# Keys of the samples by row tiles of 32 partitions, with latents turned in 32x32 blocks by VectorE

**Profiler page.** One profiled execution on the slowest core, in us unless ns is written; L12 is line 12 of the kernel. 1 busy time (PEld: TensorE's weight loads), 2 busy tenths in 40 slices (PEclk: granted clock), 3 DMA queues, 4 the chain that ended last, 5 costly groups with the idle time before them and its releaser, 6 DMA issues.

```text
span 1343.0 us, 22139 instructions
## 1 busy us (share of the span) xinstructions
PE 1278.3 (95%) x6876; PEld 1059.5 (79%) x6876; DVE 601.4 (45%) x1329; ACT 429.1 (32%) x1031; POOL 241.4 (18%) x442
## 2 busy tenths in 40 slices
PE   7999999799999999999999999988998999999897
PEld 6876877688788888877888867766787888888685
DVE  2252125445555555562223601435374555555612
ACT  2221125124344444431013212422443444444300
POOL 1110041001132233300111102400102333321010
PEclk9999899899999999998999989989998999999999
DMA  6665332236155555502467544303452444444142
GB/s 216 171 217 152 138 111 66 81 94 221 52 174 168 172 172 172 172 17 94 142 198 212 182 161 124 100 23 112 147 183 86 162 156 160 155 161 154 33 130 91
DMA packets 91032, 185.73 MB, mean 138 GB/s; under 512 B 16635, under 2 KB 52260, under 8 KB 86966
## 3 DMA queue, kind: packets, MB, share of 16 engines
q1 hardware_dynamic: 60710, 104.48, 23.4%
q0 software_dynamic: 25632, 71.85, 17.8%
q10 hardware_dynamic: 4608, 8.39, 1.7%
HBM read 170.74 MB, written 13.93 MB: 138 GB/s over the span
## 4 chain that ended last, share of the span: by engine, by line
PE 83%; issue 5%; DVE 4%; DMA 3%; SPq 1%; ACT 1%; POOLq 1%; DVEq 1%; POOL 0%; ACTq 0%; PEldq 0%
PE ps L659 25%; PE ps L559 22%; PE ps L1001 9%; PE ps L646 4%; PE ps L677 2%; PE ps L752 2%; PE ps L760 2%; PE ps L593 2%; PE ps L798 1%; DMA ring<-in_weights 1%; DMA states<-in_mlC 1%; PE ps L585 1%; PE ps L637 1%; PE ps L874 1%; SPq L311 1%
## 5 line engine op out<-in xcount | busy, mean ns | idle before, releaser
L659 PE MATMUL ps<-wk,scr 128*128 128x258 f32 x2048 | 470.6, 383 | 0.0
L659 PEld LDWEIGHTS ps<-wk,scr 128*128 128x128 f32 x2048 | 381.1, 191 | 53.7 <-issue 3.3
L559 PE MATMUL ps<-uT,ring 128*128 128x264 f32 (+1 forms) x1344 | 308.7, 393 | 1.9 <-DVE uT L1477 0.9
L559 PEld LDWEIGHTS ps<-uT,ring 128*128 128x128 f32 (+1 forms) x1344 | 249.2, 191 | 54.2 <-issue 8.1
L1331 DVE TENSOR_REDUCE ssq<-scr 128x4 f32<-128x512 f32 x256 | 170.9, 682 | 163.0 <-ACT scr L1071 162.3
L454 POOL DMA_DIRECT2D ring<-in_weights x122 | 65.3, 536 | 631.6 <-PE ps L559 378.2
L1071 ACT ACTIVATE scr<-ps 128x512 f32<-128x512 f32 x256 | 151.7, 593 | 2.3 <-DVE ssq L1331 2.3
L502 POOL DMA_DIRECT2D kr<-in_krope x256 | 135.0, 528 | 88.6 <-issue 75.7
L1068 ACT ACTIVATE raws<-ps 128x4 f32<-128x4 f32 x256 | 44.2, 173 | 292.1 <-PE ps L659 292.1
L1001 PE MATMUL ps<-pt,ring 128*128 128x264 f32 x512 | 119.0, 396 | 4.4 <-DVEq L1786 4.4
L1001 PEld LDWEIGHTS ps<-pt,ring 128*128 128x128 f32 x512 | 99.8, 196 | 22.3 <-DVEq L1786 4.7
(11 more groups left out here) (325 smaller groups left out, 1255.7 us busy)
## 6 DMA issues: line engine op xcount, KB each, us to landing
ring<-in_weights POOLq DMA_DIRECT2D x120, 512.0 KB, 4.1
lat<-in_lat SPq DMA_DIRECT2D x256, 128.0 KB, 3.2
rows<-rowscr SPq DMA_DIRECT2D x16, 1024.0 KB, 7.5
lat<-in_weights SPq DMA_DIRECT2D x8, 1024.0 KB, 4.9
kr<-in_krope POOLq DMA_DIRECT2D x256, 32.0 KB, 2.1
uT<-in_memv SPq DMA_DIRECT2D x16, 512.0 KB, 5.5
uT<-in_memk SPq DMA_DIRECT2D x16, 512.0 KB, 5.9
states<-in_ssm SPq DMA_DIRECT2D x16, 256.0 KB, 4.0
```

What stands on the lines that cost most here:

```text
L559: last = mm(ps[part, bank, 0:T], w[:, k, 0:ROPE] if m == KR else w[:, k, :], u3[:, k, :], start=k == 0, stop=k == KT - 1)
L659: last = mm(ps[:, 1 + 2 * (j % 2) + half, 0:258], latT[:, g % 2, q, c, :], wk[:, 2 * c + half, at:at + 258], start=c == 0, stop=c == 1)
```

**Timings so far.**

| what | before |
|---|---|
| median of 3 runs | 1343.51 us (1340.79 to 1344.08) |
| profiled execution | span 1343.0 us |
| TensorE busy, weight loads busy | 1278.3 us (95%), 1059.5 us (79%) |
| VectorE, ScalarE, GpSimd busy | 601.4 us (45%), 429.1 us (32%), 241.4 us (18%) |
| key products (L659) | 2048 records, 470.6 us |
| turns of latents on TensorE (L646) | 512 records, 83.0 us |
| chain of waits | PE 83%, issue 5%, DVE 4%, DMA 3% |

**Task.**

```python
k_nope = rms_norm(jnp.einsum('bkr,rhd->bkhd', all_lat, lp['w_uk']), lp['kn_nope_g'])
s = (jnp.einsum('bqhd,bkhd->bhqk', qn, k_nope)
     + jnp.einsum('bqhr,bkr->bhqk', qr, k_rope)).astype(jnp.float32) * scale
p = jax.nn.softmax(s, axis=-1).astype(lat.dtype)
ctx = jnp.einsum('bqhk,bkc->bqhc', p, lat)
```

**Patch.** The latents are turned on VectorE in 32x32 blocks, straight from SBUF to SBUF, four instructions per sample of 1024 columns each; the turned latents stand in what was `ring`. A block transpose leaves each group of 32 latents of a page on its own quadrant of partitions by the page, so four pages lie on four quadrants, and a key tile is a sum of eight products of 32 rows. The key weights are loaded into every quadrant (`wkw`, 12 transfers a layer, with room for the folded query at both ends). TensorE goes through 64 steps per sample, each with one product on every quadrant, quadrants two steps apart; the 32 key tiles of a sample go round seven banks, together with one bank for the rotary scores, which VectorE turns too. Latents get a third buffer, the loops over samples are unrolled, and the first two chunks of output weights are loaded only after the keys.

```diff
+KEY_BANKS, SKEW = 7, 2
+STEPS = 8 * 2 * PAGES // 4
+ROTARY_AT, ROTARY_ENTRY = (15, 18), 8
...
-            def turn(l, b, u, g):
-
-                pe.wait_ge(*t_sb(l, 8 * b + g))
-                for q in range(2):
-                    for c in range(2):
-                        last = nc.tensor.transpose(ps[:, 0, (2 * q + c) * P:(2 * q + c + 1) * P],
-                                                   latb[u][:, 2 * g + q, c * P:(c + 1) * P], ident)
-                last.then_inc(t_mm.sem, 1)
-
-            def keys(l, b, u, g):
-
-                pe.wait_ge(*t_sb(l, 8 * b + (g + 1)))
...
-                            last = mm(ps[:, 1 + 2 * (j % 2) + half, 0:258], latT[:, g % 2, q, c, :],
-                                      wk[:, 2 * c + half, at:at + 258], start=c == 0, stop=c == 1)
-                    last.then_inc(k_mm.sem, 1)
-
-                mm(ps[:, 5 + u, 8 * g:8 * g + 8], kr[:, u, g, :],
-                   qrs[:, bass.ds(b, 1), :].rearrange("p o h -> p (o h)"), start=True, stop=True).then_inc(pair_mm.sem, 1)
...
+            def keys(l, step):
+
+                for q in range(4):
+                    group, w = divmod(step - SKEW * q, 8)
+                    if not 0 <= group < NB * 8:
+                        continue
+                    b, p, half = group // 8, group % 8 // 2, group % 2
+                    n, u, rows_ = 4 * group + q, b % 2, slice(32 * q, 32 * q + 32)
+                    if w == 0:
+                        bank_free(l, b, n % TILES + (n % TILES >= ROTARY_ENTRY))
+                        if not half and q == 0:
+                            pe.wait_ge(*turned(l, 4 * b + p + 1))
+                    first = 260 if half else 4 * u
+                    width = 260 if half == u else 256
+                    last = mm(ps[:, key_bank(b, n % TILES), 0:width], latT[p][rows_, w].rearrange("p g b -> p (g b)"),
+                              wkw[w][rows_, first:first + width], start=w == 0, stop=w == 7)
+                    if w == 7:
+                        last.then_inc(k_mm.sem, 1)
+
+            def rotary(l, b, u, half):
...
+                r = slice(ROPE * half, ROPE * (half + 1))
+                for c in range(4):
+                    last = mm(ps[32 * c:32 * c + 32, rotary_bank(b), 256 * half:256 * half + 256], qrs[r, b, :],
+                              kr[r, u, c::4, :], start=True, stop=True)
+                last.then_inc((rot_mm if half else rot_half).sem, 1)
...
-            def copy_pair(l, b, g):
-                act.wait_ge(*t_mm(l, 8 * b + (g + 1)))
-                act.wait_ge(*pair_mm(l, 8 * b + (g - 1)))
-                fn(latT[:, g % 2], ps[:, 0, :], ACT.Copy).then_inc(t_sb.sem, 1)
...
+            def turn(l, b, p):
+
+                if p % 2 == 0:
+                    dve.wait_ge(*(lat_high if p else lat_low)[b % 3](l, 16 * 8 * (b // 3 + 1)))
+                if b:
+                    dve.wait_ge(*k_mm(l, TILES * (b - 1) + 8 * p + 8))
...
+                nc.vector.transpose(latT[p].rearrange("p j g b -> p g j b"),
+                                    latb[b % 3][:, 4 * p:4 * p + 4, :].rearrange("p g (j a) -> p g j a", j=8)
+                                    ).then_inc(turned.sem, 1)
...
+                by_page = prob8[:, u].rearrange("p (w i) h -> p i w h", i=4)
+                to = probz[32 * q:32 * q + 32, :, 4 * b:4 * b + 8].rearrange("p (w g) h -> p g w h", g=4)
+                for g in range(4):
+                    fn(to[:, g], by_page[32 * g:32 * g + 32, q], ACT.Exp, scale=MLA_SCALE)
```

More of the change, by code:

```diff
@@ L106, with key_bank, rotary_bank @@
 S_BANK = (0, 1, 6)
+LOADS = tuple(len(range(i, NB, 3)) for i in range(3))
+TILES = 2 * PAGES
+KEY_BANKS, SKEW = 7, 2
+STEPS = 8 * 2 * PAGES // 4
+ROTARY_AT, ROTARY_ENTRY = (15, 18), 8
+ENTRIES = TILES + 1
+ZERO_AT, CONTEXT_AT = 24, 44
+WIDE = 520
+TURN_AHEAD = {9: 0, 10: 1}
+TURN_START = {1: (0, 2), 3: (0, 3), 9: (1, 0), 12: (1, 1), 15: (1, 2)}
+TURN_STEPS = {2: (0, 3), 6: (1, 0), 10: (1, 1), 14: (1, 2)}
+DIVIDE_AT = (2, 5, 12, 13)
+def key_bank(b, i):
+    return (ENTRIES * b + (i if i < ROTARY_ENTRY else i + 1)) % KEY_BANKS
+def rotary_bank(b):
+    return (ENTRIES * b + ROTARY_ENTRY) % KEY_BANKS
 class Signal:
@@ L146, in build @@
         gates = gates_all[0:SSD_HEADS]
-        softp = sb("softp", [SSD_HEADS, 2, T])
+        softp_all = sb("softp", [P, 2, T])
+        softp = softp_all[0:SSD_HEADS]
         QR = sb("QR", [P, 3, T])
@@ L157, in build @@
         qabs = sb("qabs", [P, NB, 2, 4])
-        qrs = sb("qrs", [P, NB, 8])
+        qwide = sb("qwide", [P, 4, NB, 2, 4])
+        qrs = sb("qrs", [P, NB, 32])
         scur = sb("scur", [P, NB, 4])
@@ L213, in build @@
         nmB = pt[:, GATE:GATE + 4, :].rearrange("p a t -> p (a t)")[:, 0:4 * SEQ].rearrange("p (h t) -> p h t", h=4)
-        latT = scr[:, 0:1024].rearrange("p (u g c k) -> p u g c k", u=2, g=2, c=2)
-        sqd = scr[:, 1024:2048].rearrange("p (u n) -> p u n", u=2)
+        lat2 = pt[:, 0:16, :].rearrange("p a t -> p (a t)")[:, 0:4096].rearrange("p (j n) -> p j n", j=PAGES)
+        latb = [lat0, lat1, lat2]
+        latT = [ring[:, p // 2, 1024 * (p % 2):1024 * (p % 2) + 1024].rearrange("p (j g b) -> p j g b", j=8, g=4)
+                for p in range(4)]
+        xBC = xc[:, 4:8, :].rearrange("p a t -> p (a t)")
+        wkf = wk[:, :, :].rearrange("p a n -> p (a n)")
+        wkw = [scr[:, WIDE * w:WIDE * w + WIDE] for w in range(4)]
+        wkw += [t[:, WIDE * w:WIDE * w + WIDE] for t in (xBC, wkf) for w in range(2)]
+        rot = softp_all[:, :, :].rearrange("p a t -> p (a t)")[:, 0:512].rearrange("p (j n) -> p j n", j=PAGES)
+        sqd = [btok[:, :, :].rearrange("p a n -> p (a n)"), QR[:, :, :].rearrange("p a t -> p (a t)")[:, 0:512]]
         asm = sm[:, 0, 0:32].rearrange("p (u i) -> p u i", u=4)
@@ L264, in build @@
         rows_saved = sig("rows_saved", 16)
-        lat_low = [sig("lat0_low_in", 16 * 8 * 4), sig("lat1_low_in", 16 * 8 * 4)]
+        lat_low = [sig(f"lat{i}_low_in", 16 * 8 * LOADS[i]) for i in range(3)]
         kr_in = [sig("rotary0_in", 16 * 16 * 4), sig("rotary1_in", 16 * 16 * 4)]
-        lat_high = [sig("lat0_high_in", 16 * 8 * 4), sig("lat1_high_in", 16 * 8 * 4)]
+        lat_high = [sig(f"lat{i}_high_in", 16 * 8 * LOADS[i]) for i in range(3)]
+        turned, wide_in = sig("blocks_turned", 4 * NB), sig("wide_weights_in", 16 * 12)
+        qw_mm, qw_out = sig("wide_query_mm"), sig("wide_query_out")
         mk_in, mv_in, rows_in = sig("memk_in", 16 * NB), sig("memv_in", 16 * NB), sig("rows_in", 16 * NB)
@@ L271, in build @@
         q_in, cr_mm, cr_out = sig("query_in", NB), sig("context_by_feature"), sig("context_ready")
-        t_mm, t_sb, pair_mm = sig("latT", 8 * NB), sig("latT_sb", 8 * NB, 1), sig("pair_mm", 8 * NB, 2)
-        k_mm, k_sq, k_red = sig("key_mm", PAGES * NB), sig("key_squares", PAGES * NB, 2), sig("key_sums", PAGES * NB, 2)
+        rot_half = sig("rotary_first_half", NB)
+        rot_mm, rot_out = sig("rotary_scores", NB), sig("rotary_turned", NB)
+        k_mm, k_sq, k_red = sig("key_mm", TILES * NB), sig("key_squares", TILES * NB), sig("key_sums", PAGES * NB)
         k_rs, mx_in, mx_all, s_sub = sig("key_rstd", NB), sig("max_in", NB, 2), sig("max_all", NB - 1), sig("shifted", NB)
@@ L306, in places_of, with load_latents, load_wide @@
                                       min_val=0, max_val=DEPTH * POOL - 1) for j in range(PAGES)]
-            def load_latents(u, places, first=0, end=PAGES):
+            def load_latents(b, places, first=0, end=PAGES):
+                i = b % 3
                 for j in range(first, end):
-                    done = lat_low[u] if j < PAGES // 2 else lat_high[u]
-                    sp.dma_start(latb[u][:, j, :], one("lat", places[j])).then_inc(done.sem, 16)
+                    done = lat_low[i] if j < PAGES // 2 else lat_high[i]
+                    sp.dma_start(latb[i][:, j, :], one("lat", places[j])).then_inc(done.sem, 16)
+            def load_wide(l, to, c, first, n):
+                src = one("wsm", l)[:, 0:1024].rearrange("(w a) (c n) -> a c w n", a=32, c=2)[:, c, first:first + n]
+                for q in range(4):
+                    dst = to[32 * q:32 * q + 32, 0:n * WIDE].rearrange("p (w n) -> p w n", w=n)
+                    sp.dma_start(dst[:, :, 4:516], src).then_inc(wide_in.sem, 16)
             def load_big(l, n, c, wide=SLOT):
@@ L403, in _ @@
                 sp.dma_start(one("o_m", l), mT[0:4, :]).then_inc(saved.sem, 16)
+                sp.wait_ge(*n_in(l, 5))
+                load_wide(l, wkf, 1, 2, 2)
+                sp.wait_ge(*s_y(l, 8))
+                load_wide(l, scr, 0, 0, 4)
                 sp.wait_ge(*conv_saved(l, 16))
@@ L409, in _ @@
                 sp.dma_start(d["rowscr"], rows[0:NB, :]).then_inc(rows_saved.sem, 16)
+                high = places_of(l, 0)
+                sp.wait_ge(*pre_mm(l, 3))
+                sp.wait_ge(*st_mm(l, 2))
+                load_wide(l, xBC, 1, 0, 2)
                 places = places_of(l, 1)
```

(223 more changed lines are left out.)

24 lines of the change are left out of this document (5 added, 19 removed).

**Outcome.** Slower: a run takes 2.4% more time than it did.

The kernel became slower: 1377.4 us against 1343.8 us, a ratio of 1.024 (95% interval 1.022 to 1.027). The forecast was 1305 us. The time before is now the median of four runs.

What follows compares the result with a forecast made beforehand. TensorE was taken to set the end in each layer's sample part. 1343.5 us less 64 us saved plus 26 us of new costs gave 1305 us, range 1282 to 1385 us.

Steps and rivals of the forecast that it cites:

- The turns and the row tiles: TensorE, samples: latent turns leave, 128 periods x 0.47 = 60 us; a step of four 32-row products costs what one product cost.
- a saving of 64 us on TensorE: Sample part of each layer: the most to gain, from latent turns leaving TensorE and rotary products going from 18 to 14 us.
- 26 us of new costs: TensorE and layer ends: unhidden weight loads 13 us, changes between row tiles and whole products 6 us, layer ends 7 us.
- The feared way to the other side: Key steps: loads into different quadrants don't overlap, 340 us more, about 1620 us; milder, near 1360; slower overall given 0.35.
- the sum stays under a sample's period: VectorE, each sample: four block transposes at an estimated 1.1 us each, on top of 45% busy, still fit the period.
- ScalarE as relieved: ScalarE, samples: it loses its copy of the turned latents; no size given.
- The rotary products: TensorE, samples: from 128 x 0.14 = 18 us to 32 sets of four column tiles, 0.44 us each, 14 us.
- the changes of mode: TensorE, twice or three times per sample: changing between row tiles and whole products costs 6 us.
- weight loads that are not hidden: TensorE, 1024 key steps: eight weight loads instead of two, 10 to 15 ns per step not hidden, 13 us.
- The ends of the layers: Both ends of a layer: first turns, wide weights and split exponentials cost 7 us.

**Why the prediction was wrong.**

**The turns and the row tiles: right.** The forecast, 1305 us, was a saving of 64 us on TensorE less 26 us of new costs. It took the turns of latents off TensorE (60 us) and priced a step of four 32-row products like one whole product plus 10 to 15 ns. A step measured 0.435 to 0.44 us, and a product before 0.435 us. The feared way to the other side, weight loads of different quadrants that don't overlap, did not happen: eight loads of 189 ns, 1.5 us if they followed one another, lie within a step. The measured 1377 us lies within the forecast's range, which reached 1385 us, but that is luck: the one way to a slower kernel that it named was loads that don't overlap, and these did not make it slower.

**The step that failed: "the sum stays under a sample's period", so VectorE's new work was counted as free.** The forecast set 45%, VectorE's busy share of the whole span, beside four transposes of an estimated 1.1 us; in a sample before it was busy 19.7 of 35 us, 56%, and a transpose measured 1.24 us. The sum did stay under the period (25.8 us busy in a window of 36 us), and that proved nothing. The squares wait for key sums through a pair of buffers, the rotary bank waits for a turn at a fixed place in VectorE's order, and the context waits for exponentials that ScalarE spreads over four places in its order; each is a matter of when, and not only of how much. The forecast also counted ScalarE as relieved. It lost 76 us of copies, but it squares the keys in 512 pieces instead of 256 (187 us against 152 us) and makes 256 small exponentials instead of 16 (58 us against 5 us), and is busy 448 us instead of 429 us. The steady period of a sample was 35.24 us before and 35.1 to 36.1 us after. With the 16 exponentials made one, the transposes cut to an eighth and the rotary scores turned one key sum earlier, it fell to 31.9 us and the kernel to 1316.3 us. That is the main cause of the measured outcome: three holds by VectorE and ScalarE, places where TensorE waits for them, that cost 61 us of 1377, more than row tiles save. Alone, the single exponential gave 22 us, the short transposes 18 us, and the earlier rotary turn, which leaves nothing out, 15 us. With the first and the third together the kernel took 1335.9 us, so the transposes' own time is worth 20 of the 61 us. The first two edits leave needed work out, so their gains are what the holds cost and not what a correct kernel would get back.

The Trainium skill, "TensorEngine Tiling (Array Packing)", section "PSUM Bottleneck", warns that tiling speeds up TensorE but not the emptying of PSUM. The runs agree with it in part: ScalarE reads PSUM for the squares and had time (17.6 us of 36); what held it was VectorE's sums behind it and the order of the work.

**The rotary products: right; the changes of mode: somewhat under-sized.** The forecast gave the rotary products 14 us, and 6 us to the changes between row tiles and other shapes. TensorE's timeline after, around one set of four rotary products:

```profile
467.16 0.37 PE L712 MATMUL ps<-wk,ring 32*128 32x256 f32 x1
...
467.38 0.37 PE L712 MATMUL ps<-wk,ring 32*128 32x256 f32 x1
...
467.69 0.64 PE L726 MATMUL ps<-kr,qrs 64*32 64x256 f32 x8
468.26 0.49 PE L712 MATMUL ps<-scr,ring 32*128 32x260 f32 x2
...
468.58 0.39 PE L712 MATMUL ps<-scr,ring 32*128 32x260 f32 x2
```

The quadrants start within 0.02 us of one another, so a row of one stands for all. Within row tiles a record follows the last by 0.22 us. Without the set, the two records after the one at 467.38 us would start at 467.60 and 467.82 us; the second of them starts at 468.58 us. The set costs 0.76 us, of which 0.44 us is its own streaming and 0.32 us the change there and back. Two sets in each of 16 samples are 24 us: 14 us of streaming and 10 us of changes. The Trainium skill, "TensorEngine Tiling (Array Packing)", section "Key Properties", says that a change of tiling mode drains the engine; the trace agrees. With this, TensorE's own sum closes: 60 us of turns and 18 us of old rotary products go, 24 us come, 54 us are saved. The run without the three holds shows 53 us: 31.9 us per sample instead of 35.24 us, 16 times. The 13 us that the forecast allowed for weight loads that are not hidden find no place in this sum.

**The ends of the layers were mis-sized.** The forecast gave 7 us for first turns, weights and exponentials at both ends. At the end of a layer alone 6.5 us came on top, 13 us for two; 5.7 us of the 6.5 are TensorE's wait of 5.86 us for VectorE's maxima (3.03 us before) and its wait of 2.87 us for the last exponentials (none before). At the start of a layer it was about 6 us, 12 us for two. There, from 340 to 375 us, TensorE's granted clock fell as well. Windows before, then after:

```profile
340.00:375.00 35.00, 31.83 (x200) 26.75 (x199) 17.46 (x35) 13.12 (x39) 9.03 (x18) 0.95 0.26 87
```

```profile
340.00:375.00 35.00, 31.22 (x402) 24.36 (x396) 23.24 (x38) 12.76 (x54) 3.80 (x8) 0.80 0.44 156
```

A granted clock of 0.80 in 35 us is 14 us at 1.2 GHz and the rest at 2.4 GHz. It fell at about 351.7 us, after TensorE had stopped three times, for 0.57, 0.50 and 1.87 us, between 341 and 351 us; before it was 0.95 in this window. In the run with the three edits it was 0.95 too, and still its first context came 66.2 us after the first key product, where 1.69 samples at its pace are 54 us. So a start is slow without this fall of the clock too, and the clock's share stays open. With the prompt's four divisions on VectorE left out on top of the three edits the kernel took 1309.4 us, 7 us less.

**In sum:** 53 us of true saving in the samples, eaten whole by the holds, which left a period even 0.2 us longer (4 us in 16 samples); then about 13 us more at the layers' ends and about 12 us at their starts. About 2 of the 31 us are not assigned.

**What to carry to other kernels.**

When work leaves the engine that bounds a loop, write down what every other engine does in one period, in order and with its waits, before counting the saving: an engine that is 70% busy, as VectorE was here, can still hold the loop if the bounding engine waits for one item in the middle of its queue. Look first at the order, which costs nothing to change: moving one instruction by one place gave 15 us here. And with four tiles at once, read the period between two like instructions, since a busy engine may have idle quadrants.

**What the runs showed of the hardware.**

- In a steady stream, four fp32 products of 32 rows on four quadrants, each with its own weight loads of 128 columns, take as long as one of 128 rows (0.435 us for 256 to 260 columns). Their loads, 189 ns each, are hidden as well as two were.
- Going from row tiles of 32 to a set of 64x32 products and back costs 0.32 us beyond the set's own streaming of 0.44 us (467.38 to 468.58 us in the kernel after).
- A block transpose of 128x1024 fp32 from SBUF to SBUF takes 1.24 us on VectorE, and one of 128x128 0.30 us.
- An activation on 32 partitions x 32 elements takes 0.23 us, one of 128x128 0.31 us: by these durations sixteen small ones in place of one cost about 3.4 us more; at the end of a layer they took 3.8 us.
